# Hybrid decoder layer on eight cores: the first block's last tile in halves, and the sample group's small operations regrouped

### What is the reference?

```python
def _layer(h, conv_buf, lru_h0, gla_s0, segments, p):
    proj = jnp.einsum('btd,dc->btc', h, w_in)
    ...  # split into x_lru, g_lru, q, k, v, g_gla, a_lr
    u, conv_new = _causal_conv(x_lru, conv_buf, conv_w, conv_b)      # width 4
    hs, lru_hT = _rg_lru(u, lru_h0, ga_w, ga_b, gx_w, gx_b, lam)     # h = a_t * h + x_t
    y_lru = hs * jax.nn.gelu(g_lru)
    ...
    outs, s = _gla_chunks(q, k, v, log_a, ...)                       # gated linear attention
    o = o * lax.rsqrt(jnp.mean(o * o, -1, keepdims=True) + RMS_EPS)
    y_gla = o * gn_g * jax.nn.silu(g_gla)
    mix = jnp.einsum('btc,cd->btd', jnp.concatenate([y_lru, y_gla], axis=-1), w_out)
    h = _layer_norm(DEEPNORM_ALPHA * h + mix, ln1_g, ln1_b)
    ffn = jnp.einsum('btf,fd->btd', jax.nn.silu(h @ wg) * (h @ wu), wd)
    return _layer_norm(DEEPNORM_ALPHA * h + ffn, ln2_g, ln2_b), s, lru_hT, conv_new

hp = _layer_norm(jnp.concatenate([meta, x_prompt], axis=1), ln_in_g, ln_in_b)  # 8 x (16 + 2048) x 1024
hs = _layer_norm(x_sample, ln_in_g, ln_in_b)                                   # 128 x 1 x 1024
```

### What does the change do?

The cast, the transpose and the eviction of tile 4 are made in two halves of 512 columns; ScalarE evicts the first half and VectorE the second. The cast comes before the small evictions of tile 0, those of channel tiles 2 and 3 behind the x tiles 2 and 3, and the copies of the conv rows are one operation. TensorE makes x tile 2 in one piece instead of quarters. The samples' recurrence is two operations on all four channel tiles instead of two for each. The samples' values (`vs`) are evicted by VectorE instead of ScalarE. Three orders move: GpSimd's `ub(n, 2)` and `ub(n, 3)` go ahead of an `rstd`, TensorE's `T(1, p + 1)` goes behind the first gate projection, and ScalarE's `evT(1, p + 1)` with it, behind `gelu(n, 0)`.

```diff
--- before.py
+++ after.py
@@ -682,10 +682,10 @@
                 rstd(1, 16)
             ub(n, 0)
             ub(n, 1)
+            ub(n, 2)
+            ub(n, 3)
             if nx:
                 rstd(0, t_of(n + 1, 0))
-            ub(n, 2)
-            ub(n, 3)
             if n == 0:
                 e.dma_start(out=wo[:], in_=w_out).then_inc(*land("ld_wo", "wo"))
             load_at(n, "u3")
@@ -978,9 +978,9 @@
 
         small = slice(SM, SM + 32)
         bT = [room("T", 0, t) for t in range(4)]
+        bas = room("as")
         ba = room("a", 0)
         bx = [room("xl", 0, c) for c in range(2)]
-        bas = room("as")
         T(0, 0, bT[0])
         T(0, 1, bT[1])
         w.wait_ge(*at("ev", "T", 0, 1))
@@ -996,25 +996,36 @@
         xl_part(1, bx[1], 0)
         xl_part(1, bx[1], 1)
         T(0, 3, bT[3])
-        bT4 = room("T", 0, 4)
-        bx += [room("xl", 0, c) for c in (2, 3)]
+        bT4 = [room("T4", i) for i in range(2)]
+        bx.append(room("xl", 0, 2))
         w.wait_ge(*at("ev", "T", 0, 3))
-        a_part(ba, 2)
-        xl_part(0, bx[0], 2)
-        xl_part(1, bx[1], 2)
+        bx.append(room("xl", 0, 3))
+        bsm = room("sm")
         w.wait_ge(*at("win", 2))
-        bsm = room("sm")
         for c in range(4):
             proj(wx[c], 0, 128, small, ps[:, bsm, 32 * c:32 * c + 32], "xls", c)
-        T(0, 4, bT4)
-        for j in range(3):
-            xl_part(2, bx[2], j)
-        w.wait_ge(*at("ev", "T", 0, 4))
+        xl_part(0, bx[0], 2)
+
+        def T4(i):
+
+            w.wait_ge(*at("cast4", i))
+            pb = ps[:, bT4[i], :].bitcast(BF16)
+            for k in range(4):
+                t = e.transpose(out=pb[:, 128 * k:128 * k + 128], in_=hbuf(0, 4)[:, 512 * i + 128 * k:512 * i + 128 * k + 128],
+                                identity=identb[:, :])
+            t.then_inc(*up("mm_done", "mm", "T4", i))
+        T4(0)
+        a_part(ba, 2)
+        T4(1)
+        M.same(("mm", "T", 0, 4), ("mm", "T4", 1))
+        xl_part(1, bx[1], 2)
+        w.wait_ge(*at("ev", "T4", 0))
+        w.wait_ge(*at("ev", "T4", 1))
         xl_part(0, bx[0], 3)
         a_part(ba, 3)
-        for c in (1, 2):
-            xl_part(c, bx[c], 3)
-        proj(wx[3], 0, 128, slot(1), ps[:, bx[3], :], "xl", 0, 3)
+        xl_part(1, bx[1], 3)
+        for c in (2, 3):
+            proj(wx[c], 0, 128, slot(1), ps[:, bx[c], :], "xl", 0, c)
         w.wait_ge(*at("alw", 3))
         for n in range(NB):
             nx = n < 3
@@ -1120,8 +1131,6 @@
                     if n >= 1:
                         wout(p + 3)
                     yt(4 * n + 1)
-            if n >= 1:
-                T(1, p + 1)
             if n == 0:
                 w.wait_ge(*at("win", 7))
             for c in range(4):
@@ -1131,6 +1140,8 @@
                 proj(wg[c], 0, 128, hc, ps[:, b, :], "gg", n, c)
                 if c < 3:
                     fill(n, "gg%d" % c)
+                if c == 0 and n >= 1:
+                    T(1, p + 1)
                 if c == 1:
                     if nx:
                         T(0, t_of(n + 1, 2))
@@ -1212,7 +1223,7 @@
         M.same(("gb", 0, 1), ("gbev", 3))
         M.same(("gb", 1, 0), ("gbev", 5))
         M.same(("gb", 1, 1), ("gbev", 7))
-        for t in range(5):
+        for t in range(4):
             cast(0, t)
             if t == 2:
                 w.wait_ge(*at("mm", "as"))
@@ -1228,16 +1239,26 @@
                 for c in range(4):
                     w.wait_ge(*at("lexp", c))
                     e.activation(out=dv(CH + c), in_=dv(CH + c), func=AF.Ln, bias=dv(ONE)).then_inc(*up("act_done", "lsp", c))
-            if t == 3:
-                w.wait_ge(*at("mm", "xls", 3))
-                w.wait_ge(*at("xl0"))
-                for c in range(4):
-                    xs = ps[:, M.bank("sm"), 32 * c:32 * c + 32]
-                    e.activation(out=U[:, c, 0:32], in_=xs, func=AF.Identity, scale=CW(c, 3), bias=CB(c)).then_inc(
-                        *up("act_done", "uts", c))
-                    if c < 2:
-                        e.activation(out=XL[:, c, 3:19], in_=xs[:, 16:32], func=AF.Copy).then_inc(*up("act_done", "xlm", c))
-                    e.activation(out=xst[:, c, :], in_=xs[:, 0:16], func=AF.Copy).then_inc(*up("act_done", "xls", c))
+
+        def small(c):
+            xs = ps[:, M.bank("sm"), 32 * c:32 * c + 32]
+            e.activation(out=U[:, c, 0:32], in_=xs, func=AF.Identity, scale=CW(c, 3), bias=CB(c)).then_inc(
+                *up("act_done", "uts", c))
+            if c < 2:
+                e.activation(out=XL[:, c, 3:19], in_=xs[:, 16:32], func=AF.Copy).then_inc(*up("act_done", "xlm", c))
+        for i in range(2):
+            w.wait_ge(*at("h4", i))
+            if i == 0:
+                w.wait_ge(*at("mm", "T", 0, 2))
+            e.activation(out=hbuf(0, 4)[:, 512 * i:512 * i + 512], in_=xtile(4)[0][:, 512 * i:512 * i + 512],
+                         func=AF.Copy).then_inc(*up("act_done", "cast4", i))
+        M.same(("cast", 0, 4), ("cast4", 1))
+        w.wait_ge(*at("mm", "xls", 3))
+        small(0)
+        w.wait_ge(*at("mm", "T4", 0))
+        e.activation(out=hT[:, 0:4, 1024 - 128:1024], in_=ps[:, M.bank("T4", 0), :].bitcast(BF16)[:, 0:512].rearrange(
+            "p (k c) -> p k c", c=128), func=AF.Copy).then_inc(*up("act_done", "ev", "T4", 0))
+        small(1)
 
         def aev(n):
             w.wait_ge(*at("mm", "a", n))
@@ -1277,11 +1298,15 @@
                 w.wait_ge(*at("H", n - 1, c))
             e.activation(out=U[:, c, 32:544], in_=ps[:, b, :], func=AF.Identity, scale=CW(c, 3), bias=CB(c)).then_inc(
                 *up("act_done", "ev", "xl", n, c))
-            if n == 0 and c >= 2:
-                e.activation(out=XL[:, x, 3:19], in_=ps[:, M.bank("sm"), 32 * c + 16:32 * c + 32], func=AF.Copy).then_inc(
-                    *up("act_done", "xlm", c))
+            if n == 0:
+                if c >= 2:
+                    small(c)
+                    e.activation(out=XL[:, x, 3:19], in_=ps[:, M.bank("sm"), 32 * c + 16:32 * c + 32], func=AF.Copy).then_inc(
+                        *up("act_done", "xlm", c))
                 if c == 3:
-                    M.same(("ev", "sm"), ("xlm", 3))
+                    e.activation(out=xst[:], in_=ps[:, M.bank("sm"), 0:128].rearrange("p (c j) -> p c j", j=32)[:, :, 0:16],
+                                 func=AF.Copy).then_inc(*up("act_done", "xls", 3))
+                    M.same(("ev", "sm"), ("xls", 3))
 
         def zexp(n, hp):
             if n >= 1:
@@ -1531,10 +1556,6 @@
                 state(0)
             root(n, 2)
             root(n, 3)
-            if n == 0:
-                w.wait_ge(*at("mm", "vs"))
-                e.activation(out=vs, in_=ps[64:80, M.bank("vs"), :], func=AF.Copy).then_inc(*up("act_done", "ev", "vs"))
-                M.same(("vs",), ("ev", "vs"))
             if nx:
                 cast(0, t_of(n + 1, 1))
             if n >= 1:
@@ -1568,11 +1589,11 @@
                     cast(1, p + 1)
                 if i == 3 and nx:
                     cast(0, t_of(n + 1, 2))
-            if n >= 1:
-                evT(1, p + 1)
             square(4 * n + 3)
             gelu(n, 0)
             fill(n, "gg0")
+            if n >= 1:
+                evT(1, p + 1)
             gelu(n, 1)
             fill(n, "gg1")
             if nx:
@@ -1688,7 +1709,20 @@
         fin(0, 2)
         stats(0, 4)
         fin(0, 3)
-        fin(0, 4)
+        s4, x4 = xtile(4)[0], lnix(0, 4)
+        w.wait_ge(*at("rd", 0, 4))
+        e.scalar_tensor_tensor(out=s4, in0=s4, scalar=mv[:, x4, 0:1], in1=g0[:, :], op0=ALU.subtract, op1=ALU.mult).then_inc(
+            *up("dve_done", "xg", 0, 4))
+        w.wait_ge(*at("xg", 0, 4))
+        for i in range(2):
+            cs = slice(512 * i, 512 * i + 512)
+            e.scalar_tensor_tensor(out=s4[:, cs], in0=s4[:, cs], scalar=rs[:, x4, 0:1], in1=b0[:, cs], op0=ALU.mult,
+                                   op1=ALU.add).then_inc(*up("dve_done", "h4", i))
+        M.same(("h", 0, 4), ("h4", 1))
+        w.wait_ge(*at("mm", "T4", 1))
+        e.tensor_copy(out=hT[:, 4:8, 1024 - 128:1024], in_=ps[:, M.bank("T4", 1), :].bitcast(BF16)[:, 0:512].rearrange(
+            "p (k c) -> p k c", c=128)).then_inc(*up("dve_done", "ev", "T4", 1))
+        M.same(("ev", "T", 0, 4), ("ev", "T4", 1))
         w.wait_ge(*at("pvec"))
         for c in range(4):
             w.wait_ge(*at("lsp", c))
@@ -1781,10 +1815,6 @@
             w.wait_ge(*at("X", n, c))
             s0 = seq(n)
             if n == 0:
-                if c == 0:
-                    w.wait_ge(*at("slT"))
-                so = osm[:, c, 0:16]
-                e.tensor_tensor(out=so, in0=so, in1=A[:, c, 0:16], op=ALU.mult).then_inc(*up("dve_done", "hs0", c))
                 init = 0.0
             else:
                 w.wait_ge(*at("hl", n - 1, c))
@@ -1792,11 +1822,13 @@
             w.wait_ge(*at("A2", n, c))
```

(16 more changed lines are left out.)

### What does the profiler show before the change?

How to read it: one execution, slowest core, us unless ns; L and a number is a source line. 1 busy time by engine, 2 the same in 40 slices (tenths; PEclk the granted TensorE clock), 3 DMA queues, 4 the chain that set the end, 5 groups by cost and what they waited for, 6 DMA issues and landing times.

```text
span 816.5 us, 13404 instructions; the slowest of 8 cores (809.6 to 816.5 us)
## 1 busy us (share of the span) xinstructions
PE 753.0 (92%) x4500; PEld 400.4 (49%) x4500; DVE 492.3 (60%) x803; ACT 325.2 (40%) x674; POOL 195.9 (24%) x271
## 2 busy tenths in 40 slices
PE   3677798969998999999999999999999999999996
PEld 1533445434454444444454446666666644444442
DVE  7488989899957478834364665222222236667665
ACT  4568874768547358536335624112212200000000
POOL 4414532453213253211133012111100000111100
PEclk9999898989999999999999999999999999999999
DMA  7999520565397668172457724999944072333211
GB/s 161 166 191 168 156 79 30 163 171 130 104 193 177 103 144 213 46 165 46 104 127 128 183 100 142 186 186 183 186 80 78 2 242 97 103 104 132 78 68 62
DMA packets 49010, 105.66 MB, mean 129 GB/s; under 512 B 7336, under 2 KB 25512, under 8 KB 48432
## 3 DMA queue, kind: packets, MB, share of 16 engines
q0 software_dynamic: 11456, 39.59, 30.2%
q1 hardware_dynamic: 32160, 60.38, 24.2%
q10 hardware_dynamic: 5328, 4.85, 1.8%
HBM read 113.41 MB, written 31.04 MB: 177 GB/s over the span
## 4 chain that ended last, share of the span: by engine, by line
PE 76%; DVE 8%; issue 6%; ACT 5%; DMA 3%; POOL 1%; DVEq 0%; SPq 0%; ACTq 0%; POOLq 0%
PE ps L946 34%; PE ps L1179 19%; PE ps L768 6%; PE ps L781 5%; PE ps L816 5%; DMA s_wgu<-wgu 2%; PE ps L792 2%; DVE s_bst L1637 1%; PE ps L930 1%; DVE s_qB L1741 1%; DVE s_U L1725 1%; PE ps L974 1%; DVE s_Rr L1676 1%; DMA s_Rr<-xp 1%; PE ps L826 1%
## 5 line engine op out<-in xcount | busy, mean ns | idle before, releaser
L946 PE MATMUL ps<-s_hT,s_wgu 128*128 128x512 bf16 (+3 forms) x1760 | 316.5, 340 | 5.6 <-DMA s_wgu<-wgu 4.0
L946 PEld LDWEIGHTS ps<-s_hT,s_wgu 128*128 128x128 bf16 x1760 | 172.0, 98 | 140.8 <-issue 11.2
L1179 PE MATMUL ps<-s_wd,s_gT 128*128 128x512 bf16 x704 | 152.3, 379 | 1.1 <-DVE s_gT L1872 1.1
L1454 ACT ACTIVATE s_stmp<-ps 128x512 f32<-128x512 f32 (+3 forms) x110 | 56.7, 515 | 158.3 <-PE ps L946 147.5
L1872 DVE TENSOR_TENSOR s_gT<-s_stmp,ps 128x346 bf16<-128x346 f32 (+3 forms) x73 | 38.8, 532 | 125.8 <-PE ps L946 124.5
L1179 PEld LDWEIGHTS ps<-s_wd,s_gT 128*128 128x128 bf16 x704 | 68.7, 98 | 84.2 <-issue 1.6
L768 PE MATMUL ps<-s_hT,s_win 128*128 128x512 bf16 (+1 forms) x424 | 86.7, 356 | 1.0 <-ACT s_XL L1281 1.0
L1872 DVE TENSOR_TENSOR s_gst<-s_stmp,ps 128x512 bf16<-128x512 f32 x37 | 25.3, 684 | 81.0 <-PE ps L946 36.1
L631 POOL DMA_DIRECT2D s_wgu<-wgu x50 | 28.2, 565 | 189.1 <-PE ps L946 139.2
L781 PE MATMUL ps<-s_win,s_hT 128*128 128x512 bf16 x256 | 64.3, 403 | 3.8 <-ACT s_pk L1536 3.6
L768 PEld LDWEIGHTS ps<-s_hT,s_win 128*128 128x128 bf16 x424 | 37.2, 99 | 45.0 <-issue 8.8
(11 more groups left out here) (192 smaller groups left out, 932.5 us busy)
## 6 DMA issues: line engine op xcount, KB each, us to landing
s_wgu<-wgu POOLq DMA_DIRECT2D x50, 512.0 KB, 8.0
s_dres<-h_d SPq DMA_DIRECT2D x16, 512.0 KB, 3.9
y_p<-s_dres SPq DMA_DIRECT2D x32, 256.0 KB, 2.0
s_X<-xp SPq DMA_DIRECT2D x13, 512.0 KB, 7.0
h_d<-s_X SPq DMA_DIRECT2D x13, 512.0 KB, 3.3
h_d<-s_Rr SPq DMA_DIRECT2D x12, 512.0 KB, 5.6
s_wd<-wd POOLq DMA_DIRECT2D x11, 512.0 KB, 15.8
s_Rr<-h_d SPq DMA_DIRECT2D x10, 512.0 KB, 5.5
```

Source lines behind the costliest of these rows:

```text
L946: m = e.matmul(ps[:, b, 0:N], lhsT=wgu[:, x, g, k, :], rhs=hT[:, k, c0:c0 + N], start=(k == 0), stop=(k == 7))
L1179: t = e.matmul(ps[0:P, b, :], lhsT=gT[:, f, c0:c0 + P], rhs=wd[:, f, 512 * half:512 * half + 512], start=(f == 0), stop=(f == NF - 1))
L1454: e.activation(out=stmp[:, 0:N], in_=ps[:, M.bank("gu", f, t, 0), 0:N], func=AF.Silu).then_inc(*up("act_done", "ev", "gu", f, t, 0))
```

### How fast was the old version?

| | before |
|---|---|
| median of the timed runs | 820.29 us (818.75 to 899.38) |
| profiled execution, its own time | 818.02 us |
| its span, slowest core (all cores) | 816.5 us (809.6 to 816.5) |
| PE / PEld / DVE / ACT / POOL busy | 92% / 49% / 60% / 40% / 24% |
| chain that ended last | PE 76%, DVE 8%, issue 6%, ACT 5%, DMA 3% |

### What did the forecast say?

VectorE's start was taken to set the first block's pace, TensorE being seldom the limit there. Terms of 3.5 and 1.5 us, less perhaps 0.5, gave about 4.5 to 5 us off 819 to 820: 815.2 us, range 810.5 to 819.5.

### What happened to the run time?

New time over old: 0.9957, so close to no change.

The kernel with the change takes 816.85 us (median of 8 runs, 815.42 to 817.71) against 820.11 us before (now of 8 runs too; the 820.29 above is of three): ratio 0.9957, 95% interval 0.9945 to 0.997, so 3.3 us faster. Its profiled execution took 816.75 us, with a span of 815.2 us; the spans of the cores lie between 805.1 and 815.2 us.

The account below looks back on a forecast made before the run.

Parts of the forecast that it names:

- the main term: First block: VectorE's earlier convolution start sets the block's pace; 3.5 us kept of 4 to 5.
- The early start: First block: cast right behind its normalisation lets VectorE's convolution start near 35 us instead of 39.76, 4 to 5 us earlier.
- The two small evictions ahead of the later tiles: Beginning: two small evictions now ahead of the later tiles cost ScalarE under 1 us.
- The recurrence against the values' eviction: Samples' stage: recurrence saves six VectorE operations of some 0.15 us; values' eviction, some 0.6 us, takes it back.
- The moved transpose: Second block: its 3.34 us wait for the cast goes, other TensorE waits of 1 to 2 us come; 1.5 us kept.
- Weights and the slowest core: TensorE's 4.0 us of waiting for feed-forward weights may take back 0.5 us of the gain.
- The other side: Saturated DMA delivers nothing earlier, waits repay the early start, VectorE's added eviction delays the first mask: 821 us; no separate chance.

Follow-up runs that it names:

- the new beginning alone: Changed kernel with everything outside the beginning put back; mean span of cores 0 to 3 811.4 us against 813.9 for the kernel before.
- the first four experiments: The new beginning alone; the rest alone (812.9 us mean span, cores 0 to 3); whole change with transpose back (4.3 us below before); with values' eviction back (2.6 below).

### Why was the prediction right about the time, and where its sum was wrong?

The forecast was 815.2 us, in a range of 810.5 to 819.5; measured were 816.85 us, a ratio of 0.9957 (0.9945 to 0.997). It was 1.65 us too low: a term of 1.5 us did not exist, and the main term, 3.5 us for an earlier start of VectorE, came out only because of an edit that the sum left out. That the figure came so near is in part luck.

**The main cause.** The gain is made by two edits together, and most of it needs both. The last tile's cast ahead of the small evictions starts VectorE's first convolution at 35.6 instead of 40.6 us. GpSimd's moved order, in which it converts the third and fourth tiles of the convolution's output to bf16 (for the gate matmuls) ahead of its wait for the next input tile's statistic, carries the start through block 1 (blocks of 512 tokens count from 0, so this is the second). With these two alone the kernel took 816.17 us, ratio 0.9966 (0.9949 to 0.9982), as much as the whole change on another chip (0.9967). With all of the change but GpSimd's order it took 820.4 us, ratio 0.9993, and with that order alone 819.89 us, ratio 0.9997. Counted from a core's first convolution, block 2 starts 150.2 us later before, 154.3 with the early start and the old order, and 150.5 to 151.7 with both. The early start is not quite worthless by itself: on the mean core the kernel without the order was still 1.0 us below before, and the one with the new beginning alone 2.5 us, by four cores and with an error of 0.9.

**What ties them together is, by count, TensorE's clock.** In block 1 TensorE stood 2.5 us in one piece for GpSimd's conversions, before the change too. Before, the granted clock then was at half (1.2 of 2.4 GHz) for 6.8 us on five cores and 10.2 us on three. With the early start and the old order it was 13.7 us on six cores and 10.2 on two, and the stretch around it, from the block's first value projection to its first output-gate projection, took 25.0 us instead of 21.9. With early start and new order it was 6.8 us on all cores, and the stretch was 21.2 us long. The idle time hardly differs (2.5 against some 2.3 us on the median core); 6.9 us less at half clock, with TensorE busy, are worth about 3.4 us, and the stretch is 3.7 shorter. Cores of one and the same kernel agree: before, the five cores with 6.8 us at half clock took 21.9 us for the stretch, the three with 10.2 took 23.5.

The Trainium skill, in "TensorE: Matmul & The Clock Gate", section "HAM oscillation — how this bites in real kernels", tells of waits between groups of matmuls, there for transfers, after which the clock is throttled again, and counts half the throttled time as the loss. This trace agrees with that count: 3.4 by it, 3.7 measured.

Why the same wait of 2.5 us is followed by a longer spell at half clock when everything comes 4 us earlier is not shown by any run; 13.7 us were seen on six of eight cores of one kernel and on three of four cores of another (the new beginning alone). Nor is it shown that the wait alone brings the clock down. Right behind it, in every kernel, stand the 32 narrow matmuls of the samples, with 2 columns each, and on three cores of the whole change's two profiles, where the idle time in the stretch was only 1.1 us, the clock was at half for 6.8 us all the same. No run takes these matmuls away or moves them.

Point by point:

- **The early start, forecast at 4 to 5 us.** Right: 5.0 us on the median core, and the cause as forecast, since TensorE's wait of 2.87 us for the cast is gone.
- **The two small evictions ahead of the later tiles, under 1 us of ScalarE.** About right in size: their four operations take 1.1 us. But nothing that the timeline shows is delayed by them, as ScalarE still waits 0.53 and 1.17 us for TensorE behind them. What did grow is elsewhere: from the first convolution to the value projection it takes 19.5 us instead of 18.4, with the new beginning alone as well. x tiles 2 and 3 are now made whole between the first x tile and the low-rank projection, which starts 2.5 us behind the first convolution on the median core (3.1 on the slowest) where it was 1.3 before, and VectorE's scan waits for what follows from it. That this is the whole cause is not shown.
- **The recurrence against the values' eviction, zero in sum.** Right within the intervals: with neither of them and without the moved transposes the ratio is 0.9966, and with all 0.9967. But the balance was struck for a wrong reason, by adding the lengths of operations. The real effect of the eviction was a wait: TensorE stood 3.6 us for ScalarE to free the values' bank, and 1.3 us with VectorE doing it. Less than that reaches the end: with this eviction alone put back, cores 0 to 3 were 1.4 us longer on the mean than with the whole change, and with the recurrence and the transposes put back as well, the time shows nothing of it.
- **The moved transpose, 1.5 us.** Wrong. With it put back, block 2 started at 187.0 us; with it moved, at 186.2 and 187.3, and the mean span of cores 0 to 3 was 4.3 and 4.0 us below the kernel before. The 3.3 us for the cast became waits of 2.8 and 1.3 us for the state and the gate, of a kind that the forecast had named and priced too low.
- **GpSimd's moved order.** This is the step that failed: it was left out of the sum. The profile of before had the wait (2.5 us of TensorE for GpSimd's conversions in block 1), and the diff moved what causes it. Behind the early start it is worth 2.1 us by the ratios (0.9993 against 0.9967) and 2.9 us on the mean core (813.5 against 810.6), and without it nearly nothing of the forecast gain would have come.
- **Weights and the slowest core, 0.5 us.** Too small. The median core starts block 2 5.4 us earlier and ends, by the profile, 4.8 us earlier, but the slowest core only 1.3 (815.2 against 816.5), and by the timed medians 3.3. Cores part in block 2, where it takes 89.3 to 94.9 us before and 89.4 to 97.8 after from the first value projection to block 3.

Core 6 of the profile after, TensorE's waits for these weights from 214 to 312 us (in total, times, longest), and its window (span; busy time of TensorE, its weight loads, VectorE, ScalarE, GpSimd; granted clock, DMA share, GB/s):

```profile
PE ps L946 <- DMA s_wgu<-wgu: 4.9, 2, 3.9
```

```profile
214.00:312.00 98.00, 92.64 (x539) 47.99 (x541) 64.10 (x99) 49.98 (x99) 35.09 (x47) 0.93 0.71 151
```

and core 1, from 213 to 303 us:

```profile
PE ps L946 <- DMA s_wgu<-wgu: 0.6, 1, 0.6
```

```profile
213.20:302.60 89.40, 88.27 (x535) 45.55 (x534) 63.84 (x99) 49.63 (x99) 35.04 (x47) 0.98 0.79 172
```

The same work takes 98.0 and 89.4 us. The difference is 4.3 us more wait for feed-forward weights, and the rest the lower clock (0.93 against 0.98 in the mean). The metric counts the core that fares worst, so part of a shift of all cores does not show. That the spread itself became larger by the change is not shown; two profiles are too few.

- **The other side, data that arrive no earlier.** It happened on some cores only: the slowest core after waited 2.7 us, up to 58.9 us, for the next tile's rows, a wait that the slowest core before did not have. In this profile VectorE waited 1.1 to 4.7 us for such rows on four of the eight cores, and the two that waited longest (3.6 and 4.7 us) started block 1 at 108.5 and 107.5 us, the others at 103.6 to 105.1. So this eats part of the early start where it happens.

### What carries over to other kernels?

An engine that works in a fixed order holds back ready work behind a wait: look for short operations whose inputs were done long ago, and put them ahead of it. A gain early in the program has to be followed to the next places where the engine that sets the end still stands, and the clock of what comes after has to be read there too: here the same stretch took 21 or 25 us. And when parts of a change are judged, take one out of the whole as well as adding one to the old kernel: here GpSimd's order was worth 0.03% alone and 0.26% within the whole.

### What was not expected of the hardware?

A wait of the same length, 2.5 us, was followed by 6.8 to 10.2 us at half clock before the change and by 10.2 to 13.7 us with all but one order of it. With that order, idle time of 1.1 to 2.5 us in two to four pieces was followed by 6.8 us on every core.

In the profiles before and after the change the clock has two levels alone, half and full, and from some 266 us to the last 5 us it was granted in full on every core, with eight cores at dense matmuls. A third value, 0.81 of full, stands in the profiles of the first four experiments: on cores 4 to 7 in 13 to 18 spells of 2 to 12 us, 77 to 120 us in all, and on some of cores 0 to 3 in one or two spells of 15 us.
